# Rotary half-swap by SBUF-to-SBUF DMA instead of a permutation matmul

### What does this kernel compute?

```python
def apply_rotary(x, cos, sin):
    x1, x2 = jnp.split(x, 2, axis=-1)
    ...
    return jnp.concatenate([x1 * c - x2 * s, x1 * s + x2 * c], axis=-1)

def axial_rotary(x, row_id, col_id):        # branch A: two halves of 64 dims
    ...
    return jnp.concatenate([apply_rotary(x[..., :half], cr, sr),
                            apply_rotary(x[..., half:], cc, sc)], axis=-1)

def partial_rotary(x, pos):                 # branch B: first 32 of 128 dims
    ...
    return jnp.concatenate([apply_rotary(x[..., :PARTIAL_ROPE_DIM], c, s),
                            x[..., PARTIAL_ROPE_DIM:]], axis=-1)

    qa = axial_rotary(rms_norm(qa.reshape(B, S, A_Q_HEADS, HEAD_DIM), q_norm_gain[l]), row_id, col_id)
    ka = axial_rotary(rms_norm(ka.reshape(B, S, A_KV_HEADS, HEAD_DIM), k_norm_gain[l]), row_id, col_id)
    ...
    qb = partial_rotary(qb.reshape(B, S, nh, HEAD_DIM), pos)...
    kb = partial_rotary(kb.reshape(B, S, nh, HEAD_DIM), pos)...
```

### What was edited?

The three fp32 matrices are no longer used. In branch A the swap of `qn` is made by four DMAs of 32 partitions from SBUF to SBUF, issued by SyncE, and the sine product reads the swapped tile from SBUF; the squares are written as bf16, the mean of squares is a bf16 matmul with ones, and the 1/128 moves into the scale of the square root. In branch B two DMAs of 16 partitions swap the copied tile, the copy takes 32 partitions instead of 128, and the sine product moves from `rope1` to `rope2`.

```diff
--- before.py
+++ after.py
@@ -393,17 +393,32 @@
         rec = af(11776, 12288)
         tmp = af(12288, 12800)
 
-        def qk_norm_rope_A(bi, gcol, t0, dst, dstkey):
+        sqb = sq.bitcast(BF16)[:, 0:512]
+
+        def swapA_dma(dst_, src_, srckey, dstkey):
+            for (d0, s0) in ((0, 32), (32, 0), (64, 96), (96, 64)):
+                S.dma("sp", dst_[d0:d0 + 32, :], src_[s0:s0 + 32, :], "swA", reads=[srckey], writes=[dstkey])
+
+        def normA(bi, gcol):
             ps = pb[bi][:]
-            ACT(sq, ps, AF.Square, [PS(bi)], ["sq"])
-            MM(pb[2][:], meanF, sq, True, True, ["sq", "cf"], [PS(2)])
-            ACT(stdt, pb[2][:], AF.Sqrt, [PS(2), "eps"], ["stdt"], scale=1.0, bias=eps_t[:, 0:1])
+            ACT(sqb, ps, AF.Square, [PS(bi)], ["sq"])
+            MM(pb[2][:], ones_bf, sqb, True, True, ["sq", "cbf"], [PS(2)])
+            ACT(stdt, pb[2][:], AF.Sqrt, [PS(2), "eps"], ["stdt"], scale=1.0 / 128, bias=eps_t[:, 0:1])
             RCP(stdt, stdt, ["stdt"], ["stdt"])
             STT(qn, ps, qkg[:, gcol:gcol + 1], stdt, [PS(bi), "qkg", "stdt"], ["qn"])
-            MM(pb[3][:], permA, qn, True, True, ["qn", "cf"], [PS(3)])
+
+        def ropeA1(t0):
+            swapA_dma(t2, qn, "qn", "t2")
             TT(t1, qn, rope[:, 0, t0:t0 + 512], ALU.mult, ["qn", "rope"], ["t1"])
-            TT(t2, pb[3][:], rope[:, 1, t0:t0 + 512], ALU.mult, [PS(3), "rope"], ["t2"])
+
+        def ropeA2(t0, dst, dstkey):
+            TT(t2, t2, rope[:, 1, t0:t0 + 512], ALU.mult, ["t2", "rope"], ["t2"])
             TT(dst, t1, t2, ALU.add, ["t1", "t2"], [dstkey])
+
+        def qk_norm_rope_A(bi, gcol, t0, dst, dstkey):
+            normA(bi, gcol)
+            ropeA1(t0)
+            ropeA2(t0, dst, dstkey)
 
         def interleave(main, side):
             nm, ns = len(main), len(side)
@@ -461,21 +476,19 @@
                         MM(pb[bi][:, 0:n], wslot[:, k, :], hT[:, k, t0:t0 + n], (k == 0), (k == 15), [wkey] + hk(k, t0, n), [PS(bi)])
 
             def c0(bi):
-                ACT(sq, pb[bi][:], AF.Square, [PS(bi)], ["sq"])
+                ACT(sqb, pb[bi][:], AF.Square, [PS(bi)], ["sq"])
 
             def c1(bi):
-                MM(pb[2][:], meanF, sq, True, True, ["sq", "cf"], [PS(2)])
-                ACT(stdt, pb[2][:], AF.Sqrt, [PS(2), "eps"], ["stdt"], scale=1.0, bias=eps_t[:, 0:1])
+                MM(pb[2][:], ones_bf, sqb, True, True, ["sq", "cbf"], [PS(2)])
+                ACT(stdt, pb[2][:], AF.Sqrt, [PS(2), "eps"], ["stdt"], scale=1.0 / 128, bias=eps_t[:, 0:1])
                 RCP(stdt, stdt, ["stdt"], ["stdt"])
                 STT(qn, pb[bi][:], qkg[:, 0:1], stdt, [PS(bi), "qkg", "stdt"], ["qn"])
 
             def c2(t0):
-                MM(pb[2][:], permA, qn, True, True, ["qn", "cf"], [PS(2)])
-                TT(t1, qn, rope[:, 0, t0:t0 + 512], ALU.mult, ["qn", "rope"], ["t1"])
+                ropeA1(t0)
 
             def c3(t0):
-                TT(t2, pb[2][:], rope[:, 1, t0:t0 + 512], ALU.mult, [PS(2), "rope"], ["t2"])
-                TT(qaT[:, t0:t0 + 512], t1, t2, ALU.add, ["t1", "t2"], [qkey])
+                ropeA2(t0, qaT[:, t0:t0 + 512], qkey)
 
             def silu(t0, bi):
                 ACT(sga[:, t0:t0 + 512], pb[bi][:], AF.Silu, [PS(bi)], [gkey])
@@ -622,15 +635,16 @@
             def evac_rope(bi, t0, n_, buf, bkey, own, j):
                 xs_ = xs_l[j]
                 ACT(deint(buf, g, t0, n_, own), nat(pb[bi][:, 0:n_], g), AF.Copy, [PS(bi)], [bkey])
-                CP(xs_[:, 0:n_], pb[bi][:, 0:n_], [PS(bi)], [("xs", j)])
+                CP(xs_[0:32, 0:n_], pb[bi][0:32, 0:n_], [PS(bi)], [("xs", j)])
 
             def rope1(t0, n_, j):
                 xs_, t2_ = xs_l[j], t2_l[j]
-                MM(pb[PB_SW][:, 0:n_], permB, xs_[:, 0:n_], True, True, [("xs", j), "cf"], [PS(PB_SW)])
-                TT(t2_[0:32, 0:n_], pb[PB_SW][0:32, 0:n_], rope[0:32, 1, t0:t0 + n_], ALU.mult, [PS(PB_SW), "rope"], [("t2", j)])
+                S.dma("sp", t2_[0:16, 0:n_], xs_[16:32, 0:n_], "swB%d" % j, reads=[("xs", j)], writes=[("t2", j)])
+                S.dma("sp", t2_[16:32, 0:n_], xs_[0:16, 0:n_], "swB%d" % j, reads=[("xs", j)], writes=[("t2", j)])
 
             def rope2(t0, n_, buf, bkey, own, j):
                 xs_, t2_ = xs_l[j], t2_l[j]
+                TT(t2_[0:32, 0:n_], t2_[0:32, 0:n_], rope[0:32, 1, t0:t0 + n_], ALU.mult, [("t2", j), "rope"], [("t2", j)])
                 TT(xs_[0:32, 0:n_], xs_[0:32, 0:n_], rope[0:32, 0, t0:t0 + n_], ALU.mult, [("xs", j), "rope"], [("xs", j)])
                 TT(deint(buf[0:32], g, t0, n_, own), nat(xs_[0:32, 0:n_], g), nat(t2_[0:32, 0:n_], g), ALU.add,
                    [("xs", j), ("t2", j), bkey], [bkey])
```

### What did one profiled run look like?

The page is one execution under the profiler, slowest core; times in us unless marked ns, Lnnn a source line. Parts: engine busy times, 40 slices in busy tenths (PEclk is TensorE's granted clock), DMA queues, the critical chain, the costliest instruction groups (busy, mean ns, idle before and its releaser), DMA issues.

```text
span 1846.6 us, 18495 instructions; the slowest of 8 cores (1841.1 to 1846.6 us)
## 1 busy us (share of the span) xinstructions
PE 1409.2 (76%) x6452; PEld 634.2 (34%) x6452; DVE 674.1 (37%) x912; ACT 469.8 (25%) x807; POOL 140.5 (8%) x151
## 2 busy tenths in 40 slices
PE   0245776787888787778778778877859999999893
PEld 0231222333333232333333334333324444444341
DVE  1445322434333442334254453435451222222124
ACT  1541112545454554111211211121111111111003
POOL 1000000000000000000100000010002121220000
PEclk9556887988899898899989988998979999999997
DMA  9751112212221211333332433333119888793904
GB/s 198 186 148 12 12 18 28 23 12 23 23 23 12 23 12 24 35 35 35 35 35 23 38 32 35 35 37 30 17 13 120 77 75 83 69 83 104 211 11 182
DMA packets 229178, 102.81 MB, mean 56 GB/s; under 512 B 215968, under 2 KB 224416, under 8 KB 224416
## 3 DMA queue, kind: packets, MB, share of 16 engines
q0 software_dynamic: 223376, 63.14, 35.7%
q1 hardware_dynamic: 5712, 38.49, 6.0%
HBM read 156.35 MB, written 8.39 MB: 89 GB/s over the span
## 4 chain that ended last, share of the span: by engine, by line
PE 66%; DVE 16%; DMA 6%; issue 6%; ACT 5%; DVEq 0%; SPq 0%; ACTq 0%; POOLq 0%; POOL 0%
PE pb L165 66%; DVE s_arena L165 14%; ACT s_arena L165 4%; DMA s_yaT<-x 4%; DMA s_wsl<-wout 2%; DVE s_ybT L165 1%; ACT s_wsl L165 1%; DMA s_rope<-ropeA 1%; ACT L165 0%; DVE s_hT L165 0%; DVEq L163 0%; ACT s_stat L165 0%; DVE s_stat L165 0%; ACTq L163 0%; SPq L165 0%
## 5 line engine op out<-in xcount | busy, mean ns | idle before, releaser
L165 PE MATMUL pb<-s_hT,s_wsl 128*128 128x512 bf16 (+2 forms) x3584 | 829.2, 383 | 64.1 <-DVE s_arena L165 29.1
L165 PEld LDWEIGHTS pb<-s_hT,s_wsl 128*128 128x128 bf16 x3584 | 347.9, 101 | 485.1 <-issue 146.4
L165 ACT ACTIVATE s_arena<-pb 128x512 bf16<-128x512 f32 (+4 forms) x576 | 269.3, 500 | 741.4 <-PE pb L165 667.9
L165 PE MATMUL pb<-s_arena 128*128 128x512 bf16 (+3 forms) x864 | 243.9, 337 | 92.8 <-ACT s_arena L165 53.8
L165 PE MATMUL pb<-s_arena,s_cf 128*128 128x512 f32 (+1 forms) x224 | 152.0, 772 | 102.3 <-DVE s_arena L165 98.8
L165 POOL DMA_DIRECT2D s_wsl<-w_in x92 | 105.2, 1146 | 1321.2 <-PE pb L165 1167.5
L165 DVE TENSOR_TENSOR s_arena<-pb,s_arena 128x512 f32<-128x512 f32 (+1 forms) x144 | 90.3, 647 | 256.6 <-PE pb L165 254.9
L165 DVE RECIPROCAL s_arena<-s_arena 128x512 f32<-128x512 f32 (+1 forms) x28 | 106.6, 3806 | 183.1 <-ACT s_arena L165 183.0
L165 PEld LDWEIGHTS pb<-s_arena 128*128 128x128 bf16 x864 | 88.1, 104 | 245.6 <-issue 185.3
L165 PE MATMUL pb<-s_arena,s_cbf 128*128 128x512 bf16 (+2 forms) x448 | 140.0, 339 | 0.0
L165 DVE COPY s_arena<-pb 128x512 f32<-128x512 f32 (+4 forms) x124 | 66.9, 568 | 117.1 <-PE pb L165 82.5
(11 more groups left out here) (37 smaller groups left out, 558.5 us busy)
## 6 DMA issues: line engine op xcount, KB each, us to landing
s_wsl<-w_in POOLq DMA_DIRECT2D x92, 512.0 KB, 7.8
s_yaT<-x SPq DMA_DIRECT2D x16, 1024.0 KB, 6.3
s_hT<-x SPq DMA_DIRECT2D x8, 1024.0 KB, 19.3
y<-s_arena SPq DMA_DIRECT2D x8, 1024.0 KB, 4.0
s_wsl<-wba POOLq DMA_DIRECT2D x16, 256.0 KB, 9.8
s_rope<-wout POOLq DMA_DIRECT2D x2, 2048.0 KB, 26.7
s_wsl<-wout POOLq DMA_DIRECT2D x2, 2048.0 KB, 45.0
s_rope<-ropeA SPq DMA_DIRECT2D x2, 1024.0 KB, 11.2
```

The costliest lines, as they stand in the source:

```text
L165: ins = getattr(engine, fn[0])(**fn[1])
```

### How fast was the old version?

| what | value |
|---|---|
| time, median of 3 runs (lowest to highest) | 1851.32 us (1850.33 to 1852.04) |
| profiled execution, its time | 1848.36 us |
| profiled execution, span of the slowest core | 1846.6 us |
| PE matmul busy | 1409.2 us (76%) |
| VectorE busy | 674.1 us (37%) |
| ScalarE busy | 469.8 us (25%) |
| chain that ended last | PE 66%, DVE 16%, DMA 6%, issue 6%, ACT 5% |

### What did the forecast say?

TensorE was taken to bound the stages touched: 1851 us less 138 us of work, less 51 us of idle time, plus 30 us of DMA waits gave 1692 us. Predicted 1690 us, between 1635 and 1765 us.

### Did it help?

Slower: a run takes 4.4% more time than it did.

The changed kernel is slower: 1933.0 us median (1925.2 to 2015.9) against 1850.8 us of the kernel before in the same runs, ratio 1.044, 95% interval 1.042 to 1.047. The forecast was 1690 us.

The account below looks back on a forecast made before the run.

Parts of the forecast that it names:

- 138 us of TensorE work: TensorE's queue: 88 swap and 24 fp32 mean matmuls leave, 24 bf16 mean matmuls (10 us) return; about 138 us gained.
- 51 us of its idle time: TensorE's 102 us idle before the removed matmuls, nearly all for VectorE: half counted as gained, 51 us.
- 30 us for waits on the DMAs: VectorE's waits for 88 DMA swaps, mostly hidden by projections between copy and sine product: 0.35 us each, 30 us lost.
- about 3 us by estimate: Swap of 64 KB or less lands after about 3 us, estimated from a 256 KB SyncE load landing in 4.9 us.
- The way to the other side that the prediction named: Swap latency exposed on VectorE at branch B's 64 tiles, holding masks: 314 us against 189 gained, 1976 us; slower, chance 0.06.
- The prediction's hope, that less idle time would raise the clock: In the touched stages, shorter idle time may raise the granted clock, 0.81 to 0.89; left in the range.

### Why was the prediction wrong?

The forecast was 1690 us, from 1851 us less 138 us of TensorE work, less 51 us of its idle time, plus 30 us for waits on the DMAs. Measured were 1933 us, 4.4% slower (ratio 1.044, 1.042 to 1.047).

**The main cause: the parts of one swap land one after another.** The swap of branch A is four DMAs, that of branch B two, and every part declares the same tile as written, so SyncE waits for one to land before it issues the next: 136 waits of 2.01 us on average, 273 us. A swap of branch A took 8.0 us instead of the time of one DMA. With nothing changed but a dependency key of its own for each part, it took 3.8 us, VectorE waited 130 instead of 307 us for swaps, and the kernel took about 1840 us (ratio 0.994, 0.991 to 0.998): 92 us less than the changed kernel and faster than before. Serial landings are thus more than the 82 us lost.

**The step that failed: "I count 0.35 us lost for each of the 88, 30 us."** This was the price of the 88 swaps, on the ground that TensorE's projections hide a swap's landing in most places. By the difference to a kernel with no swap DMAs at all (ratio 0.954, about 1766 us) the swaps cost 167 us, 1.9 us each. Two things were wrong in it. I took one landing for the whole swap, about 3 us by estimate, and did not count the DMAs of a swap or read what the scheduler does with two writers of one key, which stands in `_deps` of the kernel. A single landing itself was 1.9 us (median), shorter than I took it. And I looked for work between the copy and the sine product in TensorE's list, where there is some, and not in VectorE's. In branch A the VectorE list holds one product of 0.69 us between the norm and the sine product; at the swap followed VectorE stood still for 7.34 us, with the reciprocal of 3.35 us that ends an attention block behind it, and TensorE then stood 8.90 us in front of a bank. TensorE's waits for VectorE rose from 202 to 368 us on the same core.

**With the DMAs side by side, order is most of what is left in branch A.** With the sine product also moved behind the next tile's norm or part of the next projection, the kernel took 1803 us (ratio 0.971, 0.961 to 0.980), and key and head stage fell from 139.9 and 447.1 us to 118.9 and 430.5 us, near the 125.0 and 426.7 us without any swap; part of this is likely due to the new order of the norms itself, as the key stage is 6 us below that of the kernel without swaps. The Trainium skill, page "DMA: Bandwidth & Descriptors", section "Rules for kernel authors", gives this rule: issue the DMA early, compute, and wait for its semaphore late. The runs agree for branch A by 38 us. In branch B the same experiment moved the product of 24 of the 64 tiles by four accumulation steps in TensorE's list and, in the preparation compared, by nothing in VectorE's, and gained nothing (655 against 649 us); it looked at the wrong list again, and does not test the rule.

**The second error: 189 us (138 and 51) counted as gained, 85 us were there.** With the swaps left out and everything else as in the change, the kernel was 85 us faster than before. On one core of each the three stages had become 96 us shorter. The 138 us were the busy time of the group of fp32 matmuls, 148 us, less 10 us for their bf16 substitutes. TensorE as a whole became only 104 us less busy in the three stages; in branch B, where the group shows 82 us (77.9 us for the tiles of 512 columns and 4.1 us for smaller ones), it was 63 us. The rest shows as longer busy time of the other groups: over the whole kernel the same 3328 projection matmuls took 827 instead of 808 us and the same 512 matmuls for scores and attention products of branch A 194 instead of 184 us. Whether these had overlapped with the fp32 matmuls or ran at a lower clock is not settled. Of the 102 us idle time in front of the fp32 matmuls, half was counted as gained; none was, as TensorE stood idle for 304 us of the three stages instead of 296 us. In branch B 38 us of it reappeared as 42 us in front of projections and attention products. TensorE's waits for VectorE there were 116 us before and 122 us without swaps, and VectorE had no less to do: it was busy 290 us in branch B in the kernel before and 292 us without swaps. That this is the reason is argued from these numbers, not tested.

**What held.** Without the fp32 matmuls and with nothing in their place the kernel is faster, by the 85 us; it is VectorE that waits for the DMA, 307 us in the changed kernel, and the loss comes by that way. The way to the other side that the prediction named, a swap's latency exposed on VectorE in front of the masks of branch B, is the right mechanism, but its price of 314 us was too high for branch B alone, where VectorE waited 105 to 115 us for swaps, and it missed branch A, where it waited 192 us. It was given a chance of 0.06.

**The clock is not the main cause.** The granted clock in the three stages is a mean over two levels, 1.2 and 2.4 GHz; it fell from 0.78, 0.88 and 0.89 to 0.72, 0.82 and 0.83 of full speed, with the longer waits of TensorE. After such waits (2.56 and 0.62 us in the changed kernel, at 386.6 and 387.8 us) matmuls of 512 columns started every 0.43 us until 393 us and every 0.22 us from then on. With the permutation matmul of branch B put back, its stage had 0.89 and 668.5 us again, while the stages of branch A kept 0.72 and 0.82. With a key of its own for each part the clock stayed at 0.74, 0.85 and 0.85, below that of the kernel before, and every stage was still shorter than before. What the lower clock adds to a stage was not separated from the waits. The prediction's hope, that less idle time would raise the clock, was not put to the test: even without any swap TensorE's idle time in the stages did not shrink, and the clock was 0.78, 0.86 and 0.88.

### What carries over to other kernels?

Before a matmul is replaced by DMAs, count the DMAs on the chain and look at what each one waits for before it is issued; with a scheduler that tracks whole tiles, parts that fill different partitions need keys of their own, or n parts cost n landings. Then look at the list of the engine that uses the result, not at the busiest engine: what stands between the issue and the use in that list is all that hides the landing, and everything behind the use waits too; an edit that is to move the use helps only if it moves it in that list. And take idle time in front of a removed instruction as gained only if the engine that it waited for gets less to do.

### What was not expected of the hardware?

A DMA from SBUF to SBUF of 32 partitions, 64 KB, landed 1.9 to 2.0 us after its issue (medians), and one of 4 KB 1.7 us, so size hardly matters between these two (those of 32 KB took 1.9 us one at a time and 2.4 to 2.7 us when two or more were under way). A few took longer: SyncE's longest wait for one was 7.7 us. An issue holds SyncE for about 0.5 to 0.6 us. Four of them for different partitions overlapped well: issued 0.6 us apart, the last one had landed 2.0 us after its own issue. The Trainium skill, page "DMA: Bandwidth & Descriptors", section "Rules for kernel authors", says of two transfers to disjoint partition halves that they serialize; this was not seen here, where four took 3.8 us together and 8.0 us when each waited for the one before. The weight loads that ran at the same time landed in 8.1 us (median) against 7.8 us before, so no burden from the added 10 MB shows in them (7.4 us with the parts of a swap side by side and 8.9 us with no swaps at all, so the spread between kernels is larger than this difference).
